# Differential heads: scores of two row blocks issued together, and two sums of squares as two rounded products each

## The chip, the cores and the metric

The kernel runs on one core of a Trainium2 chip. The metric is the device time of one execution in microseconds (us). TensorE is called PE here, VectorE DVE, ScalarE ACT and SyncE SP, as the profile calls them.

## What is computed

Three transformer blocks over 512 tokens of width 1024. The change touches the mixer of the second block alone, differential attention with 8 heads. Of one head, in the reference's terms:

```python
q = rms_norm(q.reshape(b, s, DIFF_HEADS, 2, DIFF_HEAD_DIM), q_g)   # 64 wide, two maps a head
k = rms_norm(k.reshape(b, s, DIFF_HEADS, 2, DIFF_HEAD_DIM), k_g)
q1 = partial_rope(q[..., 0, :], positions)                         # q2, k1, k2 likewise
...
a = attn_map(q1_blk, k1) - lam * attn_map(q2_blk, k2)              # softmax(q k^T) under a mask by chunks
o = jnp.einsum('bhqk,bkhd->bqhd', a.astype(v.dtype), v)
...
o = rms_norm(o.reshape(b, s, DIFF_HEADS, DIFF_V_DIM), sub_g) * (1.0 - lam_init)
return jnp.einsum('bse,ed->bsd', o.reshape(b, s, DIFF_HEADS * DIFF_V_DIM), w_out)
```

Two of the norms in it need a sum over partitions, which PE makes as a product with a matrix of ones: the key's (over 64 rows each of two maps) and the output's (over 128 rows).

## The kernel before

All engines run programs written out by hand, in order, and meet at semaphores. Weights are held as a rounded part and a rest (`w_hi`, `w_lo`, in the one-pass type f32r), activations likewise (`h_hi`, `h_lo`), and a 128-wide tile of a projection is three parts of eight products of 128x512: hi by hi, lo by hi, hi by lo (`product`, line 1828, into one of the two banks `lin`). SP loads a weight tile, ACT rounds it (`hi`, line 551), DVE forms the rest (`split`, line 963).

A differential head n runs on all three engines (`head` in each engine's `differential`) while the tiles of head n+1 (key j=0, query j=1, value j=2) are projected between its pieces, so that PE always has products to fill with. PE's pieces are: `scores(n, i)` for the row blocks i = 0..3 (line 2013, two maps on 64 rows each, widths 128 to 512), `turn_diff(n, i)`, which transposes the mixed weights `diff` of block i into the bank `misc` (line 2026), `qk_sum` (the key's sum of squares at line 2035, in full f32; the query's at line 2038), `weigh` (line 2048), `out_sum` (the output's sum of squares, line 2060, in full f32) and `turn_values` (line 2054). Of ACT: `exps` (line 630), `keep_turned`, the copy of the turned block out of `misc` (line 650), `qk_square` (line 635), `out_norm` (lines 660 to 664). Of DVE: `maxima` (lines 1173, 1177), `mix` (lines 1185 to 1191), the tiles out of `lin` (line 1198) and the rotary parts (lines 1206 to 1221). Seven heads carry a next head's projection; the eighth fills with the first tiles of the output projection instead (`begin_out`, line 1854).

Of the kernel before, what the change touches and what calls it, by code (L numbers as in the profile page):

```python
# [17 lines left out]
P = 128  # L18
SEQ = 512
# [135 lines left out]
def three_blocks(nc, tables, x, positions, attn_norm, w_in, w_out, q_norm, k_norm, lambda_q1, lambda_k1,  # L155
# [19 lines left out]
    with ctx:  # L175
        def sem(name):
            return ctx.enter_context(nc.semaphore(name))
# [75 lines left out]
        dmax, dsum, dinv = (new(f"d{k}", [P, 2, 2]) for k in ("max", "sum", "inv"))  # L253
        q_inv = [new(f"q_inv{s}", [P, NB, 2]) for s in range(2)]
        o_sq, o_rs, o_n = (new(f"o_{k}", [P, SEQ]) for k in ("sq", "rs", "n"))

        new = place(0)
        yp_hi, yp_lo = new("yp_hi", [P, 4, SEQ], f32r), new("yp_lo", [P, 4, SEQ], f32r)
# [121 lines left out]
        df_z, df_max, df_p, df_mix = sem("df_z"), sem("df_max"), sem("df_p"), sem("df_mix")  # L380
        df_tr, df_copied, df_pv, df_vtr, df_vt = sem("df_tr"), sem("df_copied"), sem("df_pv"), sem("df_vtr"), sem("df_vt")
        df_sq, df_sum, df_rs, df_gain, df_qk = sem("df_sq"), sem("df_sum"), sem("df_rs"), sem("df_gain"), sem("df_qk")
        df_osq, df_osum, df_ors, df_o = sem("df_osq"), sem("df_osum"), sem("df_ors"), sem("df_o")

        pl_0, pl_step, pl_mix = sem("pl_0"), sem("pl_step"), sem("pl_mix")
# [156 lines left out]
        def _(act):  # L542
# [81 lines left out]
            def differential(u0, v0):  # L624
                def exps(n, i):

                    N = P * (i + 1)
                    act.wait_ge(df_max, n.of(12, 3 * i + 3))
                    for m in range(2):
                        act.activation(prob[i % 2][m][:, 0:N], S[2 * (i % 2) + m][:, 0:N], ACT.Exp,  # L630
                                       bias=dmax[:, i % 2, m:m + 1], scale=q_inv[n.slot][:, i, m:m + 1], accum_out=dsum[:, i % 2, m:m + 1]).then_inc(df_p, 1)

                def qk_square(n, j):
                    act.wait_ge(evac, n.of(3, v0 + j + 1 + CREDIT))
                    act.activation(q_sq[:, :], q_raw[j][:, :], ACT.Square).then_inc(df_sq, 1)

                def qk_scale(n, j):
                    rs = q_inv[n.slot][:, :, :] if j else q_rs[:, :]
# [16 lines left out]
                    act.activation(vt[n.slot][:, :, :], misc[:, :].rearrange("p (b c) -> p b c", b=NB), ACT.Copy)\  # L655
                       .then_inc(df_vt, 1)

                def out_norm(n):
                    act.wait_ge(df_pv, n.of(1, 2))
                    act.activation(o_sq[:, :], ob[:, :], ACT.Square).then_inc(df_osq, 1)  # L660
                    act.wait_ge(df_osum, n.of(1, 1))
                    act.activation(o_rs[:, :], S[2][:, :], ACT.Ln, scale=1.0 / P, bias=eps_col).then_inc(df_ors, 1)
                    act.wait_ge(df_ors, n.of(2, 3))
                    act.activation(o_rs[:, :], o_rs[:, :], ACT.Exp, scale=-0.5).then_inc(df_ors, 1)

                def head(n, last):
                    u = n.scale(3) + (u0 + 3)
                    hi(u + 1 if not last else At(u0 + 3 * KT + 1))
                    exps(n, 0)
                    exps(n, 1)  # L670
                    keep_turned(n, 0)
                    if not last:
                        qk_square(n + 1, 0)
                    keep_turned(n, 1)
                    if last:
                        act.wait_ge(wo_row, 5)
                        hi(At(U_WO[1] + 2))
                    else:
                        hi(u + 2)
                    exps(n, 2)  # L680
                    exps(n, 3)
                    if not last:
                        qk_scale(n + 1, 0)
                    keep_turned(n, 2)
                    if not last:
                        qk_square(n + 1, 1)
# [7 lines left out]
                    out_norm(n)  # L694
                    if not last:
                        values(n + 1)
                hi(At(u0 + 2))
# [249 lines left out]
        def _(dve):  # L947
# [219 lines left out]
            def differential(u0, v0):  # L1167
# [12 lines left out]
                def mix(n, i):  # L1180

                    N, c = P * (i + 1), i % 2
                    s = Steps(dve, df_mix, n.scale(16) + 4 * i)
                    dve.wait_ge(df_p, n.of(8, 2 * i + 2))
                    s.did(dve.reciprocal(dinv[:, c, :], dsum[:, c, :]))
                    s.settle()
                    s.did(dve.tensor_scalar(dinv[:, c, 1:2], dinv[:, c, 1:2], cols[:, C_NLAM:C_NLAM + 1], None, ALU.mult))
                    s.settle()
                    s.did(dve.tensor_scalar(prob[c][1][:, 0:N], prob[c][1][:, 0:N], dinv[:, c, 1:2], None, ALU.mult))
                    s.settle()  # L1190
                    s.did(dve.scalar_tensor_tensor(diff[c][:, 0:N], prob[c][0][:, 0:N], dinv[:, c, 0:1], prob[c][1][:, 0:N],
                                                   ALU.mult, ALU.add))
# [24 lines left out]
                def key_scaled(n):  # L1217
# [2 lines left out]
                    dve.wait_ge(df_rs, n.of(4, 2))  # L1220
                    s.did(dve.tensor_tensor(kb[n.slot][:, :], q_n[:, :], q_rs[:, :], ALU.mult))

                def output(n):
                    s = Steps(dve, df_o, n.scale(3) + 3)
                    dve.wait_ge(df_ors, n.of(2, 4))
                    s.did(dve.scalar_tensor_tensor(o_n[:, :], ob[:, :], cols[:, C_SUB:C_SUB + 1], o_rs[:, :], ALU.mult, ALU.mult))
                    s.settle()
                    s.did(dve.tensor_scalar(o_hi[:, n.ds(), :], o_n[:, :], 1.0, None, ALU.mult))
                    s.settle()
                    s.did(dve.tensor_tensor(o_lo[:, n.ds(), :], o_n[:, :], o_hi[:, n.ds(), :].bitcast(f32), ALU.subtract))  # L1230

                def head(n, last):
# [3 lines left out]
                    if not last:  # L1236
                        qkv_tile(n + 1, 0)
                    split(u + 1)
                    if last:
                        keep_row(1, 0)  # L1240
                    maxima(n, 2)
# [12 lines left out]
                    if not last:  # L1254
                        qkv_tile(n + 1, 1)
                        key_scaled(n + 1)
                        qk_parts(n + 1, 1)
                        split(u + 2)
                        qk_turn(n + 1, 1)
                        split(u + 3)  # L1260
                        qkv_tile(n + 1, 2)
                        maxima(n + 1, 0)
                        maxima(n + 1, 1)
# [7 lines left out]
                qkv_tile(At(0), 0)  # L1271
                turned.settle()
                split(At(u0 + 2))
                qk_parts(At(0), 0, False)
                qk_turn(At(0), 0)
                qkv_tile(At(0), 1)
# [530 lines left out]
        def _(pe):  # L1807
# [197 lines left out]
            def differential(u0, v0, late):  # L2005
# [23 lines left out]
                def qk_sum(n, j, ahead=True):  # L2029
# [2 lines left out]
                    if j and ahead:  # L2032
                        pe.wait_ge(df_p, n.of(8, -2))
                    if j == 0:
                        pe.matmul(ob[:, :], table("ones64"), q_sq[:, :], start=True, stop=True).then_inc(df_sum, 1)
                        return
                    for b in range(NB):
                        ins = pe.matmul(S[0][:, 2 * b:2 * b + 2], q_sq[:, P * b:P * b + P], table("ones64")[:, 0:P:64], start=True,
# [15 lines left out]
                        ins = pe.transpose(misc[:, b * P:(b + 1) * P], vf[:, b * P:(b + 1) * P], table("ident"))  # L2054
                    ins.then_inc(df_vtr, 1)

                def out_sum(n):
                    pe.wait_ge(df_osq, n.of(1, 1))
                    pe.wait_ge(df_p, n.of(8, 8))
                    pe.matmul(S[2][:, :], table("ones"), o_sq[:, :], start=True, stop=True).then_inc(df_osum, 1)  # L2060

                def linear(n, j, parts=(0, 1, 2), late=None):
                    product(n.scale(3) + (u0 + j), n.scale(3) + (v0 + j), h_hi, h_lo, parts=parts, late=late)

                def head(n, last):
# [3 lines left out]
                    pe.wait_ge(df_ors, n.of(2, 1))  # L2069
                    scores(n, 1)  # L2070
                    if not last:
                        linear(n + 1, 0)
                    else:
                        pe.wait_ge(df_o, n.of(3))
                        begin_out(1, 0, (0, 1, 2), range(KT - 2))
                        pe.wait_ge(df_o, n.of(3, 3))
                        begin_out(1, 0, (0, 1, 2), [KT - 2])
                    pe.wait_ge(df_vt, n.of(1, 1))
                    turn_diff(n, 0)
                    scores(n, 2)  # L2080
                    turn_diff(n, 1)
                    scores(n, 3)
                    if not last:
                        linear(n + 1, 1, (0,))
                        pe.wait_ge(df_o, n.of(3, 1))
                        qk_sum(n + 1, 0)
                        linear(n + 1, 1, (1, 2))
                    else:
                        begin_out(1, 1, (0, 1, 2))
                    turn_diff(n, 2)  # L2090
                    if not last:
# [10 lines left out]
                    weigh(n, last)  # L2102
                    if not last:
                        linear(n + 1, 2, (2,))
                    else:
                        begin_out(1, 3, (0,))
                    out_sum(n)
                    if last:
                        begin_out(1, 2, (2,))
                        begin_out(1, 3, (1,))  # L2110
                    if not last:
                        turn_values(n + 1, n.of(3, v0 + 6 + CREDIT))
                linear(At(0), 0, late=late)
                sum_squares(R_DN[0])
                linear(At(0), 1)
# [2 lines left out]
                qk_sum(At(0), 1, False)  # L2118
                linear(At(0), 2, (1, 2))
                turn_values(At(0), v0 + 3 + CREDIT)  # L2120
                by_two(pe, KT, head)

            def residual(u0, v0, hi, lo, parts, late, begun=None):
# [330 lines left out]
```

## Time and profile before

| | |
|---|---|
| time, median of 3 runs | 2188.15 us (2187.53 to 2189.03) |
| the profiled execution | 2185.86 us, of which the span of instructions is 2184.0 us |
| PE busy | 2159.4 us, 99% of the span |
| DVE busy, ACT busy | 1409.2 us (65%), 794.4 us (36%) |
| chain that ended last | PE 89%, DVE 7%, ACT 2% |
| one differential head in the loop | 26.4 us, from scores to scores |

PE's busy time is not PE at its peak: a record runs from the start to a modelled end, records overlap, and a stall that is short does not show. So what an instruction costs PE is read from the distance between starts: eight one-pass products of 512 columns stand 1.82 us apart from the next eight, while each of their records is 0.39 us long. A product in full f32 is two records.

### The profile page before, as it was taken

To read this page: it belongs to the slowest core of one execution; us is meant where nothing else is said; L and a number is where in the kernel's file an instruction comes from. 1 tells how busy PE (TensorE), PEld (TensorE's weight loads), DVE (VectorE), ACT (ScalarE), POOL (GpSimd) and SP (SyncE) were. 2 spreads that over 40 slices of the span, in tenths; PEclk is the share of its full clock that TensorE was granted. 3 is DMA by queue.
4 is the path that set the end of the run, shared out by engine and by line. 5 is a ranking of instruction groups with operands and counts; after the bars stand their busy time and mean duration, and the time that the engine had idled before them with its cause. 6 is when DMAs were issued, how large, how long until landed. Compare 5 with 4: busy or idle time off the path is not lost.

```text
span 2184.0 us, 28358 instructions
## 1 busy us (share of the span) xinstructions
PE 2159.4 (99%) x10090; PEld 1719.9 (79%) x10090; DVE 1409.2 (65%) x2138; ACT 794.4 (36%) x1165; POOL 0.2 (0%) x4
## 2 busy tenths in 40 slices
PE   8999999999999999999999999999999999999998
PEld 6666788888887777888888877777788888888887
DVE  7888855554448887755554486687855567888733
ACT  6555422222235555322222224466622223222222
POOL 0000000000000000000000000000000000000000
PEclk9999999999999999999999999999999999999999
DMA  4222233333331222333333322222233333333332
GB/s 145 58 58 58 68 97 96 96 96 96 92 101 50 60 65 68 95 97 96 96 94 96 99 70 68 59 77 63 73 97 96 97 97 96 96 96 96 101 96 92
DMA packets 367251, 188.31 MB, mean 86 GB/s; under 512 B 8984, under 2 KB 366409, under 8 KB 367177
## 3 DMA queue, kind: packets, MB, share of 16 engines
q1 hardware_dynamic: 367177, 187.30, 30.0%
q8 instruction: 49, 0.80, 0.2%
q14 instruction: 25, 0.20, 0.0%
HBM read 185.18 MB, written 2.10 MB: 86 GB/s over the span
## 4 chain that ended last, share of the span: by engine, by line
PE 89%; DVE 7%; ACT 2%; issue 1%; DMA 0%; SPq 0%; DVEq 0%; ACTq 0%
PE lin L1828 78%; PE S L2013 1%; PE S L1893 1%; DVE conv L1470 1%; PE ob L2048 1%; PE lin L1854 1%; PE ob L1924 1%; ACT w_hi L551 1%; PE S L1854 1%; ACT L833 0%; PE misc L2026 0%; PE S L2180 0%; DVE soft_lo L1100 0%; DVE soft L1096 0%; PE ob L2205 0%
## 5 line engine op out<-in xcount | busy, mean ns | idle before, releaser
L551 ACT ACTIVATE w_hi<-raw 128x1024 fp32r<-128x1024 f32 x361 | 381.5, 1057 | 828.3 <-PE lin L1828 795.0
L963 DVE TENSOR_TENSOR w_lo<-raw,w_hi 128x1024 fp32r<-128x1024 f32 x361 | 441.1, 1222 | 208.1 <-ACT w_hi L551 206.6
L1828 PE MATMUL lin<-h_hi,w_hi 128*128 128x512 f32 x1928 | 489.3, 396 | 0.4
L1828 PE MATMUL lin<-h_lo,w_hi 128*128 128x512 f32 x1928 | 484.8, 393 | 0.0
L1828 PE MATMUL lin<-h_hi,w_lo 128*128 128x512 f32 x1928 | 477.9, 390 | 0.0
L1828 PEld LDWEIGHTS lin<-h_hi,w_hi 128*128 128x128 f32 x1928 | 357.7, 188 | 85.5 <-issue 12.4
L1828 PEld LDWEIGHTS lin<-h_hi,w_lo 128*128 128x128 f32 x1928 | 361.0, 188 | 74.2
L1828 PEld LDWEIGHTS lin<-h_lo,w_hi 128*128 128x128 f32 x1928 | 358.9, 188 | 76.5 <-issue 3.8
L1828 PE MATMUL lin<-gu_lo,w_hi 128*128 128x512 f32 x528 | 131.4, 389 | 0.0
L1828 PE MATMUL lin<-gu_hi,w_lo 128*128 128x512 f32 x528 | 131.4, 389 | 0.0
L1828 PE MATMUL lin<-gu_hi,w_hi 128*128 128x512 f32 x528 | 131.3, 389 | 0.0
L1294 DVE TENSOR_TENSOR up<-lin,rsB 128x512 f32<-128x512 f32 x44 | 30.4, 692 | 134.5 <-PE lin L1828 134.5
L1828 PEld LDWEIGHTS lin<-gu_hi,w_lo 128*128 128x128 f32 x528 | 99.1, 188 | 20.6
L1828 PEld LDWEIGHTS lin<-gu_hi,w_hi 128*128 128x128 f32 x528 | 99.1, 188 | 20.5
L1828 PEld LDWEIGHTS lin<-gu_lo,w_hi 128*128 128x128 f32 x528 | 99.1, 188 | 20.6
L1677 DVE SCALAR_TENSOR_TENSOR cout<-cpad,vec,cout 128x512 f32<-128x512 f32 x88 | 66.2, 752 | 12.0 <-DVE cout L1674 1.5
L1291 DVE TENSOR_TENSOR gate<-lin,rsB 128x512 f32<-128x512 f32 x44 | 30.4, 692 | 62.9 <-PE lin L1828 57.8
L556 ACT ACTIVATE sq<-xt 128x512 f32<-128x512 f32 x32 | 20.3, 633 | 131.3 <-DVE xt L981 94.5
L1641 DVE TENSOR_TENSOR g_raw<-lin,rsB 128x512 f32<-128x512 f32 x21 | 14.5, 692 | 51.3 <-PE lin L1828 51.3
L587 ACT ACTIVATE soft_t<-S 128x256 f32<-128x256 f32 (+3 forms) x32 | 22.6, 706 | 56.4 <-PE S L1896 56.4
L630 ACT ACTIVATE prob<-S,dmax,q_inv 128x128 f32<-128x128 f32 (+3 forms) x64 | 38.8, 616 | 11.3 <-DVE dmax L1177 11.3
L981 DVE TENSOR_TENSOR xt<-lin,xT 128x512 f32<-128x512 f32 x24 | 16.6, 692 | 39.9 <-PE lin L1828 39.9
(391 smaller groups left out, 2171.4 us busy)
## 6 DMA issues: line engine op xcount, KB each, us to landing
raw<-in_w_in_dram SPq DMA_DIRECT2D x108, 512.0 KB, 3.8
raw<-in_w_gate_dram SPq DMA_DIRECT2D x44, 512.0 KB, 3.8
raw<-in_w_up_dram SPq DMA_DIRECT2D x44, 512.0 KB, 3.8
raw<-in_ffn_up_dram SPq DMA_DIRECT2D x44, 512.0 KB, 3.8
raw<-in_w_down_dram SPq DMA_DIRECT2D x32, 512.0 KB, 3.7
raw<-in_w_out_dram SPq DMA_DIRECT2D x24, 512.0 KB, 3.7
raw<-in_ffn_down_dram SPq DMA_DIRECT2D x16, 512.0 KB, 3.7
raw<-in_w_down_dram SPq DMA_DIRECT2D x16, 384.0 KB, 3.4
```

The costliest lines, as they stand in the source:

```text
L551: act.activation(w_hi[u.slot][:, :, :], raw[u.slot][:, :, :], ACT.Copy).then_inc(hi_ready, 1)
L587: act.activation(soft_j, S2[g % 2][:, :, 0:SPAN[j]], ACT.Abs).then_inc(sb_soft_t, 1)
L630: act.activation(prob[i % 2][m][:, 0:N], S[2 * (i % 2) + m][:, 0:N], ACT.Exp, bias=dmax[:, i % 2, m:m + 1], scale=q_inv[n.slot][:, i, m:m ...
L963: dve.tensor_tensor(w_lo[u.slot][:, :, :], raw[u.slot][:, :, :], w_hi[u.slot][:, :, :].bitcast(f32), ALU.subtract).then_inc(lo_ready, 1)
L1291: dve.tensor_tensor(gate[:, :], lin[v.slot][:, :], rsB[:, :], ALU.mult).then_inc(evac, 1)
L1294: dve.tensor_tensor(up[:, :], lin[(v + 1).slot][:, :], rsB[:, :], ALU.mult).then_inc(evac, 1)
L1470: s.did(dve.scalar_tensor_tensor(conv[:, :], convB[:, k:k + SEQ], w[k], conv[:, :], ALU.mult, ALU.add))
L1677: s.did(dve.scalar_tensor_tensor(cout[j][:, :], cpad[j][:, k:k + SEQ], col[k], cout[j][:, :], ALU.mult, ALU.add))
L1828: ins = pe.matmul(acc, (wh, wh, wl)[part][:, k, :], (hi, lo, hi)[part][:, k0 + k, :], start=first and part == 0 and k == 0, stop=last and ...
L1854: ins = pe.matmul(acc[:, :], (wh, wh, wl)[part][:, k, :], (o_hi, o_lo, o_hi)[part][:, k, :], start=part == 0 and k == 0, stop=False, skip_ ...
L1893: pe.matmul(S2[g % 2][:, a, 0:SPAN[j]], kb[n.slot][k, P * j:P * j + P], qb[n.slot][k, P * j:SEQ], start=True, stop=True)
L1924: ins = pe.matmul(ob[cols, P * j:SEQ], vt[n.slot][:, j, cols], wgt[:, a, OFF[j]:OFF[j] + SPAN[j]], start=g == 0, stop=g == NB - 1, skip_gr ...
```

## The change

The key's square is now made twice by ACT, once in f32 (`q_sq`) and once rounded (`k_sq_hi`); DVE subtracts (`k_sq_lo`, `key_split`), and PE multiplies a rounded copy of the ones (`each64`) by both, in one pass each. The output's square is split likewise by DVE alone (`out_split`), and its two products go into the bank `lin` that the value tile has just left, instead of into `S[2]`. On PE `scores(n+1, 0)` and `scores(n+1, 1)` move from the start of head n+1 to before the output's sum of head n, and `scores(n, 2)` and `scores(n, 3)`, which had stood between the turns of blocks 0 and 1, now follow each other ahead of both turns; the turn of block 1 comes after the first eight products of the next tile. On ACT the copy of the turned block 1 moves behind the exponentials of block 2. Four waits are added on ACT and DVE, since the buffers of blocks 0 and 1 are used again sooner than the old order implied.

```diff
@@ ACT @@
                     act.wait_ge(df_max, n.of(12, 3 * i + 3))
+                    if i >= 2:
+                        act.wait_ge(df_mix, n.of(16, 4 * i - 4))
...
                     act.activation(q_sq[:, :], q_raw[j][:, :], ACT.Square).then_inc(df_sq, 1)
+                    if j == 0:
+                        act.activation(k_sq_hi[:, :], q_raw[j][:, :], ACT.Square).then_inc(df_khi, 1)
...
-                    keep_turned(n, 1)
...
                     exps(n, 2)
+                    keep_turned(n, 1)
                     exps(n, 3)
@@ DVE @@
                     s = Steps(dve, df_mix, n.scale(16) + 4 * i)
+                    if i >= 2:
+                        dve.wait_ge(df_tr, n.of(4, i - 1))
...
+                def key_split(n):
+                    dve.wait_ge(df_sq, n.of(2, 1))
+                    dve.wait_ge(df_khi, n.of(1, 1))
+                    dve.tensor_tensor(k_sq_lo[:, :], q_sq[:, :], k_sq_hi[:, :].bitcast(f32), ALU.subtract).then_inc(df_klo, 1)
+
+                def out_split(n):
+                    s = Steps(dve, df_osplit, n.scale(2))
+                    dve.wait_ge(df_osq, n.of(1, 1))
+                    s.did(dve.tensor_scalar(o_sq_hi[:, :], o_sq[:, :], 1.0, None, ALU.mult))
+                    s.settle()
+                    s.did(dve.tensor_tensor(o_sq_lo[:, :], o_sq[:, :], o_sq_hi[:, :].bitcast(f32), ALU.subtract))
...
                     split(u + 1)
+                    if not last:
+                        key_split(n + 1)
...
                         split(u + 3)
+                    out_split(n)
+                    if not last:
                         qkv_tile(n + 1, 2)
...
+                dve.tensor_copy(each64[:, :], table("ones64")).then_inc(df_each, 1)
+                key_split(At(0))
@@ PE @@
                     if j == 0:
-                        pe.matmul(ob[:, :], table("ones64"), q_sq[:, :], start=True, stop=True).then_inc(df_sum, 1)
+                        pe.wait_ge(df_each, 1)
+                        pe.wait_ge(df_khi, n.of(1, 1))
+                        pe.matmul(ob[:, :], each64[:, :], k_sq_hi[:, :], start=True, stop=False)
+                        pe.wait_ge(df_klo, n.of(1, 1))
+                        pe.matmul(ob[:, :], each64[:, :], k_sq_lo[:, :], start=False, stop=True).then_inc(df_sum, 1)
...
-                def out_sum(n):
-                    pe.wait_ge(df_osq, n.of(1, 1))
-                    pe.wait_ge(df_p, n.of(8, 8))
-                    pe.matmul(S[2][:, :], table("ones"), o_sq[:, :], start=True, stop=True).then_inc(df_osum, 1)
+                def out_sum(n, last):
+                    sums = S[2] if last else lin[(n.scale(3) + (v0 + 5)).slot]
+                    if not last:
+                        pe.wait_ge(evac, n.of(3, v0 + 6 + CREDIT))
+                    pe.wait_ge(df_osplit, n.of(2, 1))
+                    pe.matmul(sums[:, :], ones_r[:, :], o_sq_hi[:, :], start=True, stop=False)
+                    pe.wait_ge(df_osplit, n.of(2, 2))
+                    pe.matmul(sums[:, :], ones_r[:, :], o_sq_lo[:, :], start=False, stop=True).then_inc(df_osum, 1)
...
+                    scores(n, 2)
+                    scores(n, 3)
                     pe.wait_ge(df_vt, n.of(1, 1))
                     turn_diff(n, 0)
-                    scores(n, 2)
-                    turn_diff(n, 1)
-                    scores(n, 3)
+                    pe.wait_ge(df_ors, n.of(2, 1))
                     if not last:
                         linear(n + 1, 1, (0,))
+                        turn_diff(n, 1)
                         pe.wait_ge(df_o, n.of(3, 1))
                         qk_sum(n + 1, 0)
                         linear(n + 1, 1, (1, 2))
                     else:
+                        turn_diff(n, 1)
                         begin_out(1, 1, (0, 1, 2))
...
                     if not last:
                         linear(n + 1, 2, (2,))
+                        first_scores(n + 1)
+                        out_sum(n, last)
+                        turn_values(n + 1, n.of(3, v0 + 6 + CREDIT))
```

What stands in a row on PE, in the body of the loop over heads, from the last part of the next key's tile to the next query's tile. Before (`L2026` turns a block of `diff`, `L2013` and `L2016` are scores and their mask, `L2035` is the key's sum; 113 and 114 are the two buffers of `diff`):

```order
L2026 MATMUL misc<-tab,diff_113 128x128 [waits df_mix]
L2010 ISA
L2013 MATMUL S<-kb_90,qb_88 128x384 [waits df_p]
L2013 MATMUL S<-kb_90,qb_88 128x384
L2016 MATMUL S<-masks 128x64 x2
L2022 REGISTER_ALU
L2024 REGISTER_ALU [waits df_mix]
L2026 MATMUL misc<-tab,diff_114 128x128 [waits df_copied]
L2026 MATMUL misc<-tab,diff_114 128x128
L2010 REGISTER_ALU
L2013 MATMUL S<-kb_90,qb_88 128x512 [waits df_p]
```

And now (the same pieces are lines 2055, 2042, 2045 there):

```order
L2042 MATMUL S<-kb_90,qb_88 128x384 [waits df_p]
L2042 MATMUL S<-kb_90,qb_88 128x384
L2045 MATMUL S<-masks 128x64 x2
L2039 REGISTER_ALU
L2042 MATMUL S<-kb_90,qb_88 128x512 [waits df_p]
L2042 MATMUL S<-kb_90,qb_88 128x512
L2045 MATMUL S<-masks 128x64 x2
L2118 ISA
L2051 ISA [waits df_vt]
L2055 MATMUL misc<-tab,diff_113 128x128 [waits df_mix]
```

The turn of block 0 has moved from ahead of both scores to behind them.

On ACT, in the same head, from the copy of turned block 0 on. Before:

```order
L650 ACTIVATE diffT<-misc 128x128 [waits df_tr]
L634 REGISTER_ALU
L635 ACTIVATE q_sq<-q_raw_101 128x512 [waits evac]
L649 REGISTER_ALU
L650 ACTIVATE diffT<-misc 128x2x128 [waits df_tr]
```

And now:

```order
L658 ACTIVATE diffT<-misc 128x128 [waits df_tr]
L640 REGISTER_ALU
L641 ACTIVATE q_sq<-q_raw_101 128x512 [waits evac]
L643 ACTIVATE k_sq_hi<-q_raw_101 128x512
L554 REGISTER_ALU [waits raw_in1]
```

A second square stands behind the first, and both still stand behind the copy that waits for PE's turn (`df_tr`).

On DVE, in the same head, behind the rest of a weight tile. Before, the maxima of block 2 followed at once:

```order
L963 TENSOR_TENSOR w_lo_56<-raw_52,w_hi_54 128x1024 [waits hi_ready]
L1171 ISA
L1173 TENSOR_REDUCE dmax<-S 128x1 [waits df_z]
L1173 TENSOR_REDUCE dmax<-S 128x1
L136 ISA
```

And now:

```order
L972 TENSOR_TENSOR w_lo_56<-raw_52,w_hi_54 128x1024 [waits hi_ready]
L1235 ISA
L1236 ISA [waits df_sq]
L1237 TENSOR_TENSOR k_sq_lo<-q_sq,k_sq_hi 128x512 [waits df_khi]
L1180 ISA
L1182 TENSOR_REDUCE dmax<-S 128x1 [waits df_z]
L1182 TENSOR_REDUCE dmax<-S 128x1
```

An instruction that waits for ACT's second square has come between them.

## Rows read from the trace of the kernel before

**Rows 1.** The page's part 1: busy us, share of the span, instructions.

```profile
PE 2159.4 (99%) x10090; PEld 1719.9 (79%) x10090; DVE 1409.2 (65%) x2138; ACT 794.4 (36%) x1165; POOL 0.2 (0%) x4
```

**Rows 2.** Busy time by stretch: a head; a later stretch. Length, PE, PEld, DVE, ACT, POOL, clock, DMA.

```profile
794.69:821.12 26.43, 26.43 (x132) 19.34 (x131) 21.92 (x48) 14.96 (x34) 0.00 (x0) 1.00 0.21 60
...
1500.00:1550.00 50.00, 46.91 (x274) 36.71 (x273) 39.37 (x67) 33.90 (x60) 0.00 (x0) 1.00 0.22 58
```

**Rows 3.** Timeline of PE, one head: start, length of the group, instruction, count.

```profile
736.16 2.40 PE L2048 MATMUL ob<-diffT,vt 128*128 128x512 f32 x8
...
740.23 1.02 PE L2060 MATMUL S<-o_sq,tab 128*128 128x512 f32 x2
741.18 0.66 PE L2054 MATMUL misc<-tab,vf 128*128 128x128 f32 x4
741.77 0.49 PE L2013 MATMUL S<-kb,qb 64*128 64x128 f32 x4
...
742.76 2.11 PE L1828 MATMUL lin<-h_hi,w_hi 128*128 128x512 f32 x8
...
746.52 1.98 PE L1828 MATMUL lin<-h_hi,w_lo 128*128 128x512 f32 x8
748.34 0.27 PE L2026 MATMUL misc<-tab,diff 128*128 128x128 f32 x1
748.54 0.92 PE L2013 MATMUL S<-kb,qb 64*128 64x384 f32 x4
...
749.42 0.44 PE L2026 MATMUL misc<-tab,diff 128*128 128x128 f32 x2
749.79 1.13 PE L2013 MATMUL S<-kb,qb 64*128 64x512 f32 x4
...
750.88 2.11 PE L1828 MATMUL lin<-h_hi,w_hi 128*128 128x512 f32 x8
752.83 1.02 PE L2035 MATMUL ob<-q_sq,tab 128*128 128x512 f32 x2
...
755.51 1.98 PE L1828 MATMUL lin<-h_hi,w_lo 128*128 128x512 f32 x8
...
759.49 0.60 PE L2026 MATMUL misc<-tab,diff 128*128 128x128 f32 x4
...
762.59 2.40 PE L2048 MATMUL ob<-diffT,vt 128*128 128x512 f32 x8
```

**Rows 4.** Timeline of DVE in the same head; in brackets idle before and who ended it.

```profile
740.43 0.69 DVE L1198 TENSOR_TENSOR vf<-lin,rsB 128x512 f32<-128x512 f32 x1 [2.04 <-PE lin L1828]
...
749.15 1.22 DVE L963 TENSOR_TENSOR w_lo<-raw,w_hi 128x1024 fp32r<-128x1024 f32 x1
750.28 1.02 DVE L1173 TENSOR_REDUCE dmax<-S 128x1 f32<-128x384 f32 x2
...
754.17 0.17 DVE L1185 RECIPROCAL dinv<-dsum 128x2 f32<-128x2 f32 x1
...
755.08 0.62 DVE L1191 SCALAR_TENSOR_TENSOR diff<-prob,dinv,prob 128x384 f32<-128x384 f32 x1
...
757.91 0.75 DVE L1191 SCALAR_TENSOR_TENSOR diff<-prob,dinv,prob 128x512 f32<-128x512 f32 x1
```

**Rows 5.** Timeline of ACT in the same head.

```profile
738.60 0.60 ACT L660 ACTIVATE o_sq<-ob 128x512 f32<-128x512 f32 x1 [1.76 <-PE ob L2048]
...
748.71 0.28 ACT L650 ACTIVATE diffT<-misc 128x128 f32<-128x128 f32 x1 [2.67 <-PE misc L2026]
749.27 0.63 ACT L635 ACTIVATE q_sq<-q_raw 128x512 f32<-128x512 f32 x1 [0.28 <-DVE q_raw L1198]
```

**Rows 6.** Timelines ahead of the loop, where head 0 is prepared: DVE, ACT, PE.

```profile
651.90 0.69 DVE L1206 TENSOR_TENSOR q_n<-q_raw,cosK 128x512 f32<-128x512 f32 x1
...
655.32 0.63 ACT L635 ACTIVATE q_sq<-q_raw 128x512 f32<-128x512 f32 x1 [0.60 <-DVE q_raw L1198]
...
656.01 1.05 PE L2038 MATMUL S<-tab,q_sq 128*128 128x2 f32 x8 [0.81 <-ACT q_sq L635]
```

More of the change, by code:

```diff
@@ L255, in three_blocks @@
         o_sq, o_rs, o_n = (new(f"o_{k}", [P, SEQ]) for k in ("sq", "rs", "n"))
+        each64 = new("each64", [P, P], f32r)
+        k_sq_hi, k_sq_lo = new("k_sq_hi", [P, SEQ], f32r), new("k_sq_lo", [P, SEQ], f32r)
+        o_sq_hi, o_sq_lo = new("o_sq_hi", [P, SEQ], f32r), new("o_sq_lo", [P, SEQ], f32r)
         new = place(0)
@@ L382, in three_blocks @@
         df_sq, df_sum, df_rs, df_gain, df_qk = sem("df_sq"), sem("df_sum"), sem("df_rs"), sem("df_gain"), sem("df_qk")
+        df_osplit, df_each, df_khi, df_klo = sem("df_osplit"), sem("df_each"), sem("df_khi"), sem("df_klo")
         df_osq, df_osum, df_ors, df_o = sem("df_osq"), sem("df_osum"), sem("df_ors"), sem("df_o")
@@ L656, in values, with out_norm @@
                        .then_inc(df_vt, 1)
-                def out_norm(n):
+                def out_norm(n, last):
+                    sums = S[2] if last else lin[(n.scale(3) + (v0 + 5)).slot]
                     act.wait_ge(df_pv, n.of(1, 2))
@@ L661, in out_norm @@
                     act.wait_ge(df_osum, n.of(1, 1))
-                    act.activation(o_rs[:, :], S[2][:, :], ACT.Ln, scale=1.0 / P, bias=eps_col).then_inc(df_ors, 1)
+                    act.activation(o_rs[:, :], sums[:, :], ACT.Ln, scale=1.0 / P, bias=eps_col).then_inc(df_ors, 1)
                     act.wait_ge(df_ors, n.of(2, 3))
@@ L693, in head @@
                         qk_scale(n + 1, 1)
-                    out_norm(n)
+                    out_norm(n, last)
                     if not last:
@@ L2055, in turn_values, with first_scores @@
                     ins.then_inc(df_vtr, 1)
-                def out_sum(n):
-                    pe.wait_ge(df_osq, n.of(1, 1))
-                    pe.wait_ge(df_p, n.of(8, 8))
-                    pe.matmul(S[2][:, :], table("ones"), o_sq[:, :], start=True, stop=True).then_inc(df_osum, 1)
+                def out_sum(n, last):
+                    sums = S[2] if last else lin[(n.scale(3) + (v0 + 5)).slot]
+                    if not last:
[4 more added lines that the diff above has]
+                    pe.matmul(sums[:, :], ones_r[:, :], o_sq_lo[:, :], start=False, stop=True).then_inc(df_osum, 1)
                 def linear(n, j, parts=(0, 1, 2), late=None):
                     product(n.scale(3) + (u0 + j), n.scale(3) + (v0 + j), h_hi, h_lo, parts=parts, late=late)
-                def head(n, last):
+                def first_scores(n):
                     pe.wait_ge(df_qk, n.of(9, 9))
@@ L2068, in head @@
                     scores(n, 0)
-                    pe.wait_ge(df_ors, n.of(2, 1))
                     scores(n, 1)
+                def head(n, last):
                     if not last:
@@ L2104, in head @@
                         linear(n + 1, 2, (2,))
+                        first_scores(n + 1)
+                        out_sum(n, last)
+                        turn_values(n + 1, n.of(3, v0 + 6 + CREDIT))
                     else:
                         begin_out(1, 3, (0,))
-                    out_sum(n)
-                    if last:
+                        pe.wait_ge(df_p, n.of(8, 8))
+                        out_sum(n, last)
                         begin_out(1, 2, (2,))
                         begin_out(1, 3, (1,))
-                    if not last:
-                        turn_values(n + 1, n.of(3, v0 + 6 + CREDIT))
                 linear(At(0), 0, late=late)
@@ L2120, in differential @@
                 turn_values(At(0), v0 + 3 + CREDIT)
+                first_scores(At(0))
                 by_two(pe, KT, head)
```

## The prediction

> **What bounds the kernel now.** I read part 1 first: PE is busy for 99% of the span [rows 1]. Then the stretches: a differential head of 26.43 us has PE busy for all of it at the full granted clock (2.4 GHz), DVE for 21.92 and ACT for 14.96 [rows 2]. So PE sets the pace of a head, and DVE has only 4.5 us to spare. Then the timelines, to see what a piece costs PE, from start to start [rows 3], and where DVE's spare time lies: 2.04 us of it is one wait, for the value tile, after the last rest of a weight tile [rows 4]. ACT waits 2.67 us for the turn of block 0 before it copies it [rows 5]; it is harmless there, because the square behind the copy has its input only 0.28 us later and PE's key sum comes 4 us later still.
>
> **What PE saves in a head.** Eight one-pass products take 748.34-746.52 = 1.82 us, 0.23 each [rows 3].
> - Key's sum: 752.83 to 755.51 holds it and eight products, so it costs 2.68-1.82 = 0.86; two one-pass products cost 0.46. Saved 0.40.
> - Output's sum: 741.18-740.23 = 0.95, a switch to the transposes behind it included. Now two products, 0.46, and about 0.11 for the switch from scores to products. Saved 0.38.
> - Values turned: 0.59 up to the scores behind them; now products follow. The first score of each pair now has the switch from products instead. Saved about 0.19.
> - Turn, scores, turn, scores: 750.88-748.34 = 2.54. Scores 2 and 3 cost 0.88 and 1.09 apart [rows 3], 1.97. Blocks 0 and 1 together, 384 columns, cost 742.76-741.77 = 1.00, where block 2 alone, also 384, costs 0.88: a neighbour costs 0.12 more. At 0.21 per 128 columns (1.09-0.88) a block of 896 columns would cost 1.74, so the pair costs some 1.86, with a switch 1.90 (1.74 to 2.07). The turns stand among products, 0.17 and 0.22. Saved 0.25.
>
> Together 1.2 us: PE alone would need 25.2 us a head.
>
> **What the other engines get.** ACT makes a second square of 0.63 us a head, DVE a subtraction (0.69 long, 0.60 to the next start, as for the product at 651.90 [rows 6]) and the output's split, about 1.1 us. DVE's split of the output falls into its wait of 2.04 us. From 749.15 DVE runs without a wait to the end of the mixing of block 3 at 757.91+0.75 = 758.66 [rows 4]; the key's subtraction comes into this run, ahead of the maxima of block 2, and waits there for ACT's second square. The squares wait behind the copy of turned block 0, and that turn now comes behind both scores. So everything queued behind the subtraction on DVE (maxima 2 and 3, both mixings), and with it PE's turns of blocks 2 and 3, hangs on the turn of block 0. That closes a circle through three engines; I add it up once around:
> - 24 products of the next key's tile, 748.34-742.76 = 5.58 [rows 3];
> - scores 2 and 3, 1.90; from the start of turn 0 to ACT's copy 748.71-748.34 = 0.37 [rows 3, 5], taken as 0.40 after scores;
> - copy 0.28, square 0.63, second square 0.63, handing over 0.04, less 0.09 for each start ahead of the end before it (DVE's 749.15+1.22 against 750.28 shows that overlap) [rows 4, 5]: 1.40;
> - on DVE the subtraction 0.60, then 750.28 to 758.66 = 8.38 [rows 4]: 8.98;
> - to PE 0.06 (655.32+0.63 against 656.01 [rows 6]), turn 3 to the weighing 762.59-759.49 = 3.10, 0.06 more after a stall: 3.22;
> - weighing and last eight products, 740.23-736.16 = 4.07 [rows 3];
> - scores 0 and 1 with a switch 1.05; output's sum 0.57; values turned 0.35: 1.97.
>
> Sum 27.52, against 26.43 before: **+1.09 a head**. With every term at its smallest (1.74, 0.37, 1.36, 0.05, 3.10 and 1.81 for the uncertain ones) it is 27.1, with none overlapped and all switches paid 28.3: +0.6 to +1.9. PE's own sum is 25.2, so PE stalls by 2.2 us a head: turn 2 can start when block 2 is mixed, 0.40+1.40+0.60+(755.70-750.28 = 5.42) = 7.82 after turn 0, while PE's own work up to it is 0.17+1.87+0.22+0.46+3.64 = 6.4; that is some 1.4, and the other 0.7 comes before turn 3.
>
> Seven heads carry a next head: 7 x 1.09 = 7.6 us (4.4 to 13).
>
> **The ends.** Ahead of the loop PE already waits 0.81 us for the query's square, which DVE's run sets off [rows 6]. A copy of the ones (0.15 to 0.2 by its quarter width) and the subtraction, 0.60, come into that run, ahead of 651.90: +0.8 us (0.5 to 1.0). In the last head turn 1 follows turn 0 with only its copy between (0.37+0.28, less the turn: about 0.5 more), and DVE begins to mix some 0.6 later, against savings of 0.25 and 0.36 there: between -0.4 and +0.4, taken as +0.1. Its output split, 1.1 us on DVE, delays the second product, but the full-width sum of 0.86 it replaces ended no sooner.
>
> Sum 7.6+0.8+0.1 = +8.5 us. The profiled execution lies at 2185.86, 2.3 under the median of the runs; 2185.86+8.5 = 2194.4 there, and with the same distance **2196.6 us** at the median. No other stage's instructions are touched.
>
> **Rivals.** *PE keeps the pace* (the other side, faster): the turn's copy, the squares and the subtraction fit under PE's products and the circle doesn't decide. Then a head costs 25.2, 7 x -1.2 = -8.5, with +0.8 and -0.3 at the ends -8.0: 2180. For it speaks PE's 99%; the point from which it decides is a circle under 25.2, so 2.3 us would have to be missing in terms that are all, but for 0.3, read from rows. The page Perfetto Trace Analysis of the Trainium skill, section Identifying the Most-Contended Engine, says to optimize first the engine with the highest occupancy, which here is PE; by that rule the saved products would come back as time. The rows speak against it, since DVE's run is without a gap and now starts later. Chance 0.08.
>
> *Cover in part*: the circle closes at its smallest terms, +0.6 a head, and the ends cost 0.3: about +4, hardly to be told from no change. I count it within the forecast's spread and give the part under 0.2% 0.11.
>
> *The value tile comes late* (slower still): the output's two products now wait for the value tile to leave its bank, and DVE does that behind the output's split: weighing's end, ACT's square 0.60 [rows 5], 1.1 us of split, then 0.69. By my sum that meets PE after scores 0 and 1 with nothing to spare. If DVE comes 0.5 us later there, 7 x 0.5 = 3.5 more: 2200. Chance 0.06.
>
> *The clock falls*: PE now stalls twice a head. Were eight products a head (1.82) to run at 1.2 GHz, 7 x 1.8 = 13 more, about 2209. A stretch of this kernel in which PE is idle for 3.1 of 50 us keeps the full clock [rows 2], and 2.2 of 27.5 us is not much more. The page TensorE: Matmul & The Clock Gate of the Trainium skill, section Why this matters for your kernels, warns of idle gaps between bursts of products; by that rule this rival would come true only if the gaps of a head ran together. Chance 0.02.
>
> **How the numbers follow.** The circle decides with a chance of 0.84 (0.73 as forecast and above 0.2%, 0.11 within it, near its lower end), PE's pace 0.08, the late tile 0.06, the clock 0.02. About 0.2%, 4.4 us, is what a measurement of this kernel can tell from no change. So: slower 0.73+0.06+0.02 = 0.81, same 0.11, faster 0.08. The range takes the circle's bounds with the ends, +3 to +12.5 from its likelier terms, and reaches the late tile: 2191.2 to 2200.7. The faster rival and the falling clock are left out.
>
> **What would show it.** Right: heads of about 27.5 us with PE busy for about 25.3 of them; PE idle ahead of the turns of blocks 2 and 3, ended by DVE's `diff`, about 1.4 and 0.7; DVE idle some 1.6 ahead of `k_sq_lo`, ended by ACT; sums of squares at 0.23 a product. Wrong: PE without idle time and heads of 25.2 (the circle has more slack than I see), or PE waiting ahead of the output's sum for `vf` (the late tile), or a granted clock under 1.00 in these heads.

## The result, and the profile after

| | before | after |
|---|---|---|
| time, median of 6 runs | 2187.84 us (2185.70 to 2189.03) | 2197.57 us (2194.52 to 2199.84) |
| the profiled execution | 2185.86 us, span 2184.0 | 2198.03 us, span 2196.3 |

The changed kernel is slower: 1.0048 times the time before, 95% interval 1.0037 to 1.0058, or 9.7 us between the medians. The forecast was 2196.6 us with a range of 2191.2 to 2200.7, slower. The two profiled executions lie 12.2 us apart, because the one before is 2.0 us under its median and the one after 0.5 us over.

Part 1 of the page after (busy us, share, instructions) answers to [rows 1]. PE's busy time is 0.9 us less than before, in a span that is 12.3 us longer:

```profile
PE 2158.5 (98%) x10090; PEld 1720.7 (78%) x10090; DVE 1424.2 (65%) x2163; ACT 795.8 (36%) x1173; POOL 0.2 (0%) x4
```

Two neighbouring heads after, cut at the turn of block 2, by stretches (length, busy PE, PEld, DVE, ACT, POOL, clock, DMA), against the 26.43 of [rows 2]. The sum is 55.16, so a head is 27.58 us, at the full granted clock:

```profile
709.29:736.84 27.55, 25.71 (x130) 19.04 (x131) 23.79 (x52) 15.12 (x37) 0.00 (x0) 1.00 0.21 58
736.84:764.45 27.61, 25.80 (x130) 19.05 (x131) 23.73 (x52) 14.96 (x35) 0.00 (x0) 1.00 0.20 57
```

PE's timeline in the second of them and on into the next (start, length, instruction, count; in brackets idle time before and who ended it):

```profile
752.78 1.98 PE L1857 MATMUL lin<-h_hi,w_lo 128*128 128x512 f32 x8
754.68 0.92 PE L2042 MATMUL S<-kb,qb 64*128 64x384 f32 x4
...
755.46 1.11 PE L2042 MATMUL S<-kb,qb 64*128 64x512 f32 x4
...
756.53 0.33 PE L2055 MATMUL misc<-tab,diff 128*128 128x128 f32 x1
...
764.45 0.54 PE L2055 MATMUL misc<-tab,diff 128*128 128x128 f32 x3 [1.23 <-DVE diff L1202]
...
767.34 0.66 PE L2055 MATMUL misc<-tab,diff 128*128 128x128 f32 x4 [0.49 <-DVE diff L1202]
...
775.64 0.50 PE L2095 MATMUL lin<-o_sq_hi,ones_r 128*128 128x512 f32 x1
775.98 0.39 PE L2097 MATMUL lin<-o_sq_lo,ones_r 128*128 128x512 f32 x1
776.21 0.49 PE L2087 MATMUL misc<-tab,vf 128*128 128x128 f32 x3
```

ACT and DVE in the same head, timelines of each:

```profile
756.96 0.28 ACT L658 ACTIVATE diffT<-misc 128x128 f32<-128x128 f32 x1 [3.31 <-PE misc L2055]
757.13 0.62 ACT L641 ACTIVATE q_sq<-q_raw 128x512 f32<-128x512 f32 x1
757.65 0.62 ACT L643 ACTIVATE k_sq_hi<-q_raw 128x512 fp32r<-128x512 f32 x1
```

```profile
754.92 0.69 DVE L1209 TENSOR_TENSOR q_raw<-lin,rsB 128x512 f32<-128x512 f32 x1
755.52 1.22 DVE L972 TENSOR_TENSOR w_lo<-raw,w_hi 128x1024 fp32r<-128x1024 f32 x1
758.30 0.69 DVE L1237 TENSOR_TENSOR k_sq_lo<-q_sq,k_sq_hi 128x512 fp32r<-128x512 f32 x1 [1.57 <-ACT k_sq_hi L643]
758.91 1.02 DVE L1182 TENSOR_REDUCE dmax<-S 128x1 f32<-128x384 f32 x2
```

Read them in order of time. The raw key is there at 754.92+0.69 = 755.61, but ACT stands in its wait for turned block 0 until 756.96, because PE makes that turn at 756.53, behind both scores. The squares end at 758.27, DVE idles 1.57 us ahead of the subtraction, and at 764.45 PE has waited 1.23 us for block 2 of what DVE mixes next. In [rows 4] DVE ran through the same place without a wait. The waits of the whole stage, in us, times and the longest, say that this is every head:

```profile
PE misc L2055 <- DVE diff L1202: 12.6, 14, 1.4
...
DVE k_sq_lo L1237 <- ACT k_sq_hi L643: 11.0, 7, 1.6
```

Ahead of the loop, against the last of [rows 6], PE (timeline):

```profile
657.39 1.05 PE L2071 MATMUL S<-tab,q_sq 128*128 128x2 f32 x8 [1.65 <-ACT q_sq L641]
658.30 2.88 PE L1857 MATMUL lin<-h_lo,w_hi 128*128 128x512 f32 x8
660.98 2.83 PE L1857 MATMUL lin<-h_hi,w_lo 128*128 128x512 f32 x8
```

The wait has grown from 0.81 to 1.65, and the sixteen products behind it, which took 2.0 to 2.1 us for each eight elsewhere, take 2.88 and 2.83. The granted clock (the number behind the five busy times) tells why:

```profile
655.95:659.36 3.41, 1.97 (x13) 1.80 (x14) 3.27 (x7) 1.48 (x4) 0.00 (x0) 1.00 0.01 2
659.36:662.77 3.41, 3.41 (x10) 2.67 (x9) 0.78 (x2) 0.58 (x1) 0.00 (x0) 0.50 0.00 0
662.77:666.17 3.40, 2.62 (x21) 1.67 (x19) 2.25 (x4) 0.89 (x2) 0.00 (x0) 1.00 0.02 5
```

**Where the 12.3 us between the two profiled spans lie**, from equal places of the two timelines: 7.7 in the seven heads of the loop (663.16 to 848.53 before, 666.17 to 859.20 after), 2.5 ahead of it (0.85 of wait, 1.65 of lower clock), 0.3 in the last head, 0.5 before the stage and 1.3 behind it. Behind it the clock fell to 1.2 GHz in two more short stretches, in a stage that the change doesn't touch. The kernels below have none, one or two of them there, and the one that has the whole change and a third square has none, so I don't count them as the change's.

### The profile page after: what moved, and what is told of

It is laid out like the page before. It is cut to its first block, busy times and chain, and to the rows that moved or that the text cites. A ratio compares the mean times of both kernels' runs of the same rounds, so it can differ in the third digit from the quotient of the medians.

```text
span 2196.3 us, 28451 instructions
## 1 busy us (share of the span) xinstructions
PE 2158.5 (98%) x10090; PEld 1720.7 (78%) x10090; DVE 1424.2 (65%) x2163; ACT 795.8 (36%) x1173; POOL 0.2 (0%) x4
## 4 chain that ended last, share of the span: by engine, by line
PE 85%; DVE 9%; ACT 3%; issue 2%; SPq 1%; DMA 0%; DVEq 0%; ACTq 0%
PE lin L1857 75%; PE S L2042 1%; PE S L1922 1%; DVE conv L1499 1%; PE ob L2081 1%; ACT w_hi L555 1%; PE lin L1883 1%; PE ob L1953 1%; DVE dmax L1182 1%; PE S L1883 1%; SPq L429 1%; DVE soft_lo L1109 0%; ACT L842 0%; DVE soft L1105 0%; PE S L2222 0%
```

## Experiments

Theory: the change is lost to a circle through three engines (turn 0, ACT's copy and squares, DVE's subtraction and mixing, turns 2 and 3). Rival 1: the work added to DVE and ACT costs as such. Rival 2: the new order of the scores costs by itself.

**The squares first.** ACT makes both squares ahead of the copy.

```diff
-                    keep_turned(n, 0)
                     if not last:
                         qk_square(n + 1, 0)
+                    keep_turned(n, 0)
```

> The changed kernel with one edit: ACT makes both squares of the key ahead of its copy of turned block 0. Theory (a circle: turn 0, copy, squares, key's subtraction, mixing, turns 2 and 3): the squares then start when the raw key is there, about 755.6 in the trace of the changed kernel, and the subtraction follows the rest of the weight tile at 756.8 instead of 758.3. Heads of 25.7 to 26.2 us instead of 27.58, DVE's idle time ahead of k_sq_lo gone, 2184 to 2188 us in all. Rival 1 (the work added to DVE and ACT costs as such, wherever it stands): heads stay at 27.3 to 27.6, 2196 to 2198. Nothing is changed ahead of the loop, so the wait of 1.65 us and the lower clock behind it should stay, on either theory.

Measured: 2187.12 us, 0.9998 (0.9989 to 1.0007) of before; heads of 26.12. ACT, then DVE, in a head (timelines):

```profile
751.32 0.63 ACT L641 ACTIVATE q_sq<-q_raw 128x512 f32<-128x512 f32 x1 [1.99 <-DVE q_raw L1209]
751.85 0.61 ACT L643 ACTIVATE k_sq_hi<-q_raw 128x512 fp32r<-128x512 f32 x1
752.64 0.28 ACT L658 ACTIVATE diffT<-misc 128x128 f32<-128x128 f32 x1 [0.18 <-PE misc L2055]
```

```profile
750.60 0.68 DVE L1209 TENSOR_TENSOR q_raw<-lin,rsB 128x512 f32<-128x512 f32 x1
751.20 1.22 DVE L972 TENSOR_TENSOR w_lo<-raw,w_hi 128x1024 fp32r<-128x1024 f32 x1
752.50 0.69 DVE L1237 TENSOR_TENSOR k_sq_lo<-q_sq,k_sq_hi 128x512 fp32r<-128x512 f32 x1
```

The squares now wait for the key (`q_raw`), not for the turn, and DVE has no wait ahead of the subtraction. The order of two instructions on an engine that is idle for 45% of a head was worth 1.46 us a head. All the added work is still there, so rival 1, which had heads of 27.3 to 27.6 here, is refuted. But PE is busy for only 25.6 of the 26.12; a wait of 0.5 us ahead of turn 3 is left (below). The wait ahead of the loop stayed, 1.62, and the lower clock behind it.

**Turn 0 first.** The opposite cure: PE's turn goes back ahead of the scores.

```diff
-                    scores(n, 2)
-                    scores(n, 3)
                     pe.wait_ge(df_vt, n.of(1, 1))
                     turn_diff(n, 0)
+                    scores(n, 2)
+                    scores(n, 3)
```

> The changed kernel with turn 0 ahead of scores 2 and 3 again, all else as changed. Theory (the circle through turn 0): it is shorter by the scores' 1.9 us, so turn 0 is no longer what the squares wait for; the second square ends about 756.7 and DVE loses at most 0.3 there. What is left is the run of DVE from the key's tile to the mixing of block 3, which holds the heads of the kernel with the squares first at 26.1: so 26.1 to 26.4 us a head, 2187.5 to 2189.5. Rival (added work as such): heads 27.3 to 27.6, 2196 to 2198.

Measured: 2186.99 us, 0.9998 (0.9989 to 1.0007); heads of 26.14, the time 0.5 under what I expected. Either cure gives the same.

**A third square**, which nobody reads, in the changed kernel.

```diff
                     if j == 0:
+                        act.activation(spare[:, :], q_raw[j][:, :], ACT.Square).then_inc(df_khi, 1)
                         act.activation(k_sq_hi[:, :], q_raw[j][:, :], ACT.Square).then_inc(df_khi, 1)
```

> The changed kernel with a third square of the key on ACT, between the two, into a buffer that nobody reads. Theory: ACT's squares stand in the circle, so the 0.53 us from one square's start to the next come on top of every head although ACT is idle for 44% of it: heads of 28.1 us, 7 x 0.53 = 3.7, and 0.5 more ahead of the loop: 2201 to 2203 us. Rival (ACT's part is hidden, DVE's subtraction and split are what cost): heads stay at 27.6, 2197 to 2198.

Measured: 2201.24 us, 1.0064 (1.0052 to 1.0076), 3.7 over the changed kernel; heads of 28.11, which is 0.53 more. Two heads, by stretches:

```profile
716.50:772.73 56.23, 52.09 (x262) 38.15 (x262) 47.53 (x103) 31.12 (x70) 0.00 (x0) 1.00 0.20 56
```

What stands in the circle counts in full, though ACT is busy for 15.6 of 28.1 us. Ahead of the loop the wait did not grow by the 0.5 us that I expected; it is 1.63.

**One part of the change at a time.** First the changed kernel with the key's sum in full f32 (scores and output's sum stay changed):

```diff
-                        pe.matmul(ob[:, :], each64[:, :], k_sq_hi[:, :], start=True, stop=False)
...
-                        pe.matmul(ob[:, :], each64[:, :], k_sq_lo[:, :], start=False, stop=True).then_inc(df_sum, 1)
+                        pe.matmul(ob[:, :], table("ones64"), q_sq[:, :], start=True, stop=True).then_inc(df_sum, 1)
```

(second square and subtraction taken out too)

> The changed kernel with the key's sum of squares in full f32 again: no second square, no subtraction, one product of two records. Theory: DVE no longer waits for ACT's square, so the circle is open; PE alone needs 25.2 + 0.4 = 25.6 a head, and gets it: heads 25.6 to 25.9, and ahead of the loop the wait of 1.65 us falls back to about 0.8. 2180 to 2185 us. Rival 1 (added work as such): 0.60 of the 1.7 us that DVE got goes, heads 27.0, 2193. Rival 2 (the new order of the scores costs by itself, because turn 0 comes later): heads 27 or more, 2193 or more.

Then the output's sum in full f32 as well (in its new bank), so that the new order stands alone:

```diff
-                    pe.matmul(sums[:, :], ones_r[:, :], o_sq_hi[:, :], start=True, stop=False)
...
-                    pe.matmul(sums[:, :], ones_r[:, :], o_sq_lo[:, :], start=False, stop=True).then_inc(df_osum, 1)
+                    pe.matmul(sums[:, :], table("ones"), o_sq[:, :], start=True, stop=True).then_inc(df_osum, 1)
```

> The new order of scores, turns and copies alone, with both sums of squares in full f32 as before the change. Theory: nothing of DVE's run hangs on turn 0, so PE keeps the pace: 26.43 - 0.19 - 0.25 = about 26.0 a head, 2183 to 2187 us, with the last head 0 to 0.3 longer. Rival 2 (the new order costs by itself): heads of 27 or more, 2193 or more. Rival 1 says as the theory here.

And the reverse, both sums as two products in the kernel before, with its order kept:

```diff
                     split(u + 1)
+                    if not last:
+                        key_split(n + 1)
...
+                    out_split(n)
+                    if not last:
                         qkv_tile(n + 1, 2)
```

(with the second square and the products as in the change)

> The kernel before with both sums of squares as two rounded products, and the old order of scores, turns and copies. Theory: turn 0 stands ahead of the scores, so the squares wait less; the circle is shorter by the 1.9 us of scores 2 and 3 that stood in it and has 0.2 more for the values' turn: about 25.8, PE alone 25.65; some of DVE's later waits may cost on top, so heads of 25.8 to 26.5, and ahead of the loop +0.8 (with a lower clock there +2.5): 2184 to 2190 us. Rival 1 (added work as such): heads near 27.5, 2195 to 2198.

| kernel | median us | of before (95%) | a head |
|---|---|---|---|
| new order alone | 2184.57 | 0.9988 (0.9979 to 0.9997) | 26.03 |
| new order, output's sum | 2180.97 | 0.9970 (0.9958 to 0.9983) | 25.63 |
| both sums, old order | 2190.11 | 1.0011 (1.0002 to 1.0020) | 26.56 |
| the whole change | 2197.57 | 1.0048 (1.0037 to 1.0058) | 27.58 |

Two heads of the kernel with the key's sum whole, by stretches, have PE busy throughout:

```profile
709.83:761.08 51.25, 51.25 (x262) 38.41 (x262) 46.12 (x101) 29.03 (x66) 0.00 (x0) 1.00 0.21 61
```

Rival 2 is refuted: the new order by itself gains 0.40 a head. The output's sum gains another 0.40. It is the key's sum that turns the change round, and only together with the new order: from 25.63 to 27.58. With the old order it ends at 26.56, head and time both a little above what I expected, with small waits before turn 3 (0.2) and for the value tile (0.25), and it has the lower clock ahead of the loop too.

**What holds the squares-first kernel at 26.12?** DVE is busy for 23.8 of it. Either its work as a whole is the bound, or its run between the key's tile and the mixing of block 3. I took 0.46 us a head from DVE outside that run: the output's rounded square is made by ACT.

```diff
+                    act.activation(o_sq_hi[:, :], ob[:, :], ACT.Square).then_inc(df_osq, 1)
                     act.activation(o_sq[:, :], ob[:, :], ACT.Square).then_inc(df_osq, 1)
...
-                    s.did(dve.tensor_scalar(o_sq_hi[:, :], o_sq[:, :], 1.0, None, ALU.mult))
```

> The kernel with the squares first (heads of 26.12), and in it the output's rounded square made by ACT instead of DVE, which takes 0.46 us a head from DVE. What holds its heads at 26.1? Theory (a second circle: key's tile, DVE's run through the subtraction up to the mixing of block 3, turn 3, weighing, next tile): the output's split isn't in that run, so heads stay at 26.0 to 26.2, the wait of 0.5 us ahead of turn 3 stays, 2187 us. Rival (DVE's work as a whole is the bound): heads 25.6 to 25.7, 2183 to 2184 us.

Measured: 2186.74 us, 1.0002 (0.9993 to 1.0011); heads of 26.12, not a bit shorter, with the waits of PE as they were:

```profile
PE misc L2053 <- DVE diff L1203: 3.8, 7, 0.6
```

By itself this run says less than I expected of it, for what DVE was spared became a wait for ACT's second square:

```profile
DVE o_sq_lo L1242 <- ACT o_sq L670: 4.4, 7, 0.7
```

The chain of the work that ended last, which the profile follows back from instruction to instruction (here in the squares-first kernel, from one weighing to the next turn 3; the other has the same pieces), says more:

```profile
738.77 2.26 PE ob L2081 x8
...
744.30 0.25 PE lin L2097
...
744.57 0.70 ACT o_rs L671
...
746.41 0.95 ACT w_hi L555
747.36 1.98 ACT prob L636 x8
...
749.81 0.36 DVE prob L1200
...
750.60 0.69 DVE q_raw L1209
...
760.72 0.76 DVE diff L1202
...
761.53 0.66 PE misc L2055 x4
```

From 738.77 to 749.34 it runs over PE and ACT, so DVE's work as a whole isn't the bound; its run from the mixing of blocks 0 and 1 to that of block 3 is a part of it. Then that run was shortened: the key's rotary sum goes behind the mixing of block 3 (with the query's tile early, which is the next experiment's edit).

```diff
-                    else:
-                        qk_turn(n + 1, 0)
                     mix(n, 3)
...
                     if not last:
+                        qk_turn(n + 1, 0)
                         qkv_tile(n + 1, 1)
```

> The same, and on DVE the key's rotary sum (1.33 us) behind the mixing of block 3 instead of ahead of it, which shortens the run that turn 3 hangs on, and the query's tile early ahead of the loop. Theory (second circle): turn 3 no longer waits; by the sum of PE's pieces 25.2, with a wait for the value tile ahead of the output's sum taken in 25.7 a head (25.3 to 25.9), and no lower clock ahead of the loop: 2181 us (2179 to 2183). Rival (DVE's work as a whole is the bound, unchanged against the kernel with the output's square on ACT): heads as there.

Measured: 2179.77 us, 0.9969 (0.9957 to 0.9981): 7.1 us faster than before, with the whole change in it. Two heads, by stretches, and all the waits of PE in the stage:

```profile
707.51:758.64 51.13, 51.10 (x262) 38.14 (x262) 46.48 (x101) 31.04 (x71) 0.00 (x0) 1.00 0.22 62
```

```profile
PE misc L2052 <- ACT diffT L658: 0.5, 1, 0.5
```

A head is 25.56 and no turn waits for `diff` any more. DVE's load is nearly the same in both of these kernels (46.68 and 46.48 us in two heads); its order alone differs. So a second, shorter circle had taken over. The expectation had it go from the weighing straight through the next tile's products on PE. The chain above shows a longer way: output's sum, ACT's norm, its rounding of a weight tile and its exponentials of blocks 0 and 1, their mixing on DVE, and only then key's tile, rest of the weight tile, subtraction, maxima, mixing, turn 3 and weighing. The two ways are nearly equal: PE's products for the tile are recorded up to 750.45, 0.15 before DVE takes it.

Where the key's saving went can be read from PE's timelines, from the key's sum to the weighing, with that sum whole (first) and in this kernel (second):

```profile
751.26 1.02 PE L2058 MATMUL ob<-q_sq,tab 128*128 128x512 f32 x2
...
753.98 1.99 PE L1851 MATMUL lin<-h_hi,w_lo 128*128 128x512 f32 x8
```

```profile
748.82 0.48 PE L2063 MATMUL ob<-k_sq_hi,each 128*128 128x512 f32 x1
749.13 0.39 PE L2065 MATMUL ob<-k_sq_lo,each 128*128 128x512 f32 x1
...
751.19 1.98 PE L1854 MATMUL lin<-h_hi,w_lo 128*128 128x512 f32 x8
```

The sum and the eight products behind it take 2.72 and 2.37 us, and the turn ahead of it is 0.08 shorter: 0.43 saved. From there to the weighing (761.08 and 758.64) PE takes 7.10 and 7.45 us, so 0.35 is lost again, at turn 2 and at the query's sum, without a wait that the records show. Why, I have not followed further.

**The lower clock ahead of the loop.** In the changed kernel DVE takes the query's tile of head 0 out of its bank before the key's rotary parts, so the query's square comes sooner.

```diff
+                qkv_tile(At(0), 1)
                 qk_parts(At(0), 0, False)
                 qk_turn(At(0), 0)
-                qkv_tile(At(0), 1)
```

> The changed kernel with one edit ahead of the loop: on DVE the query's tile of head 0 leaves its bank ahead of the key's rotary parts instead of behind them, so the query's square waits no longer for that run. Theory A (the clock falls because of the stall of 1.65 us): the stall shrinks to some 0.2 us, the granted clock stays at 1.00 around 659, and PE gets 1.4 + 1.65 = 3.0 us: 2193.5 to 2195.5, heads as in the changed kernel, 27.58. Theory B (the fall has another cause in the changed kernel): the clock falls at about the same place all the same, 1.4 us less, 2196 to 2197.

Measured: 2194.26 us, 1.0031 (1.0019 to 1.0043), 3.3 under the changed kernel with the same heads, 27.6. PE's timeline and the stretches there:

```profile
656.89 1.05 PE L2071 MATMUL S<-tab,q_sq 128*128 128x2 f32 x8 [0.15 <-ACT q_sq L641]
657.81 2.09 PE L1857 MATMUL lin<-h_lo,w_hi 128*128 128x512 f32 x8
659.73 1.98 PE L1857 MATMUL lin<-h_hi,w_lo 128*128 128x512 f32 x8
```

```profile
655.90:659.30 3.40, 3.25 (x19) 2.52 (x18) 3.19 (x7) 2.22 (x5) 0.00 (x0) 1.00 0.26 78
659.30:662.70 3.40, 2.62 (x13) 1.88 (x12) 2.89 (x5) 0.14 (x1) 0.00 (x0) 1.00 0.00 0
```

The stall is gone and with it the lower clock.

**The key's sum whole, with both ends mended.** The kernel of the second row of the table, with the query's tile early and the last head's turn 1 behind eight products.

```diff
                     else:
+                        begin_out(1, 1, (0,))
                         turn_diff(n, 1)
-                        begin_out(1, 1, (0, 1, 2))
+                        begin_out(1, 1, (1, 2))
```

> The kernel with the key's sum in full f32 and the rest as changed (2181.0), with the query's tile early ahead of the loop as well, and in the last head the turn of block 1 behind the first eight products of the output projection's next tile. Theory: heads stay at 25.63; ahead of the loop the wait of 0.82 us goes, in the last head the wait of 0.52 us for ACT's copy: 2179.0 to 2180.3 us.

Measured: 2180.01 us, 0.9971 (0.9960 to 0.9981), heads of 25.63. The wait ahead of the loop fell from 0.82 to 0.11. The last head gained nothing: its 0.5 us moved from turn 1 to turn 3, where it is DVE that ends it:

```profile
PE misc L2049 <- DVE diff L1200: 0.5, 1, 0.5
```

It has about the time of the kernel with the rotary sum moved (2179.77); the two were not timed side by side.

## Why the prediction held, point by point

- **What bounds the kernel.** The step that decided was not to stop at [rows 1]. The page Perfetto Trace Analysis of the Trainium skill, section Identifying the Most-Contended Engine, says to optimize the engine with the highest occupancy first, and to judge TensorE's headroom by other measures than its matmuls' busy time. The change follows the first half, and the time did not follow: PE's busy time fell by 0.9 us and the span grew by 12.3. Saved PE time came back only where the circle was open (new order and output's sum: all of it).
- **What PE saves.** Order 0.19+0.25 = 0.44 forecast, 0.40 measured; output's sum 0.38 forecast, 0.40 measured. The key's 0.40 is 0.43 where it stands, with the circles open. With all three the least head seen is 25.56 against the forecast 25.2, since 0.35 is lost behind it.
- **The circle.** 27.52 a head forecast, 27.58 measured; 7.6 us for the seven heads forecast, 7.7 measured. The largest term not read from a row, the scores next to each other, was taken as 1.90: 756.53-754.68 = 1.85. DVE's idle time: 1.6 forecast, 1.5 to 1.6. PE's stalls: 1.4 and 0.7 forecast; as idle time 1.05 to 1.36 and 0.49 to 0.58, and from start to start, against the kernel with the key's sum whole, 1.39 (764.45-761.24, where that one takes 1.82) and 0.66 (767.34-764.75 against 1.93). One sign missed: the records have PE busy for 25.7 to 25.8 of a head, not 25.3. Squares first, turn first and the third square show the circle by opening it at two places and lengthening it at a third.
- **What I didn't see in it** is that a second circle of 26.1 stood right behind the first. The forecast named DVE's run as a part of the first circle alone; that it closes one without turn 0, through ACT's exponentials of blocks 0 and 1, it did not ask.
- **The ends** are the mis-sized term: +0.9 forecast, +2.8 measured. The wait of the query's sum came as forecast, +0.84. The clock did not: the rival had it falling within the heads, where PE's stalls are short and the records show 1.00; it fell ahead of the loop, once, and cost 1.65 us. The last head cost 0.3, not 0.1, within its bounds; turn 1 waits 0.52 us for ACT's copy of turn 0, as the forecast had it (about 0.5).
- **The late tile** did not come: the output's two products start 0.34 apart and PE has no wait for `vf` in the loop. *PE keeps the pace* is refuted by the idle time ahead of turns 2 and 3.
- **How near it came.** The mechanism was right, and so was the price of a head. By the trace the change costs 7.7+2.8 = 10.5 us, 2.0 more than the sum of 8.5; that the medians differ by only 9.7, and that the median of 2197.57 lies within 1.0 of the forecast, is in part luck. Three readings in the working are slightly off and change nothing: scores 0 and 1 take 0.99 (not 1.00), 896 columns by the slope given cost 1.72 (not 1.74), and the key's sum comes 3.6 us behind the square's start (not 4).

## What to carry to other kernels

Before shortening the busiest engine, follow one head once around through the other engines and add up: if that circle is as long as the busiest engine's own sum, an instruction put into it costs its full length (the third square here), however idle its engine looks. Look then for the place in each engine's order where something stands behind a wait that it doesn't need: here one swap on ACT was worth 1.46 us a head, one on DVE 0.56, and with both and two smaller moves the same change gains 7 us instead of losing 10. When one circle opens, sum up the next one before counting the gain; the profile's chain of the work that ended last names its pieces.

## What the runs showed of the hardware

Ahead of the loop the granted clock fell from 2.4 to 1.2 GHz in each of the six kernels in which PE had stalled there for 1.62 to 1.65 us (the changed kernel, squares first, turn first, third square, both sums, output's square on ACT), and stayed at 1.00 in the six in which it had stalled for 0.82 us or less. This is one profiled execution of each kernel. In the changed kernel PE had been busy for 1.97 of the 3.41 us before the fall. The stretch at 0.50 cost about 1.65 us, so the stall cost twice its own length; in the turn-first kernel the clock stayed low for 6.8 us. The page TensorE: Matmul & The Clock Gate of the Trainium skill, section Why this matters for your kernels, warns of idle gaps between bursts of products. The runs agree that a gap can bring the clock down, but the gaps it warns of are longer than the 1.65 us that went ahead of the fall here. In the heads PE idled 1.05 to 1.36 us at one place and 0.49 to 0.58 at the next, seven times over, at a granted clock of 1.00. Whether it is the length of one stall or its neighbours that decides, these runs don't tell.
